# A hybrid encoder layer on eight cores: x handed in turned, and its norm multiplied in at evacuation

**Profile.** One profiled execution on the slowest core, in us unless ns is written; L12 is line 12 of the kernel. 1 busy time (PEld: TensorE's weight loads), 2 busy tenths in 40 slices (PEclk: granted clock), 3 DMA queues, 4 the chain that ended last, 5 costly groups with the idle time before them and its releaser, 6 DMA issues.

```text
span 504.8 us, 11524 instructions; the slowest of 8 cores (496.9 to 504.8 us)
## 1 busy us (share of the span) xinstructions
PE 446.4 (88%) x4856; PEld 359.8 (71%) x4856; DVE 228.5 (45%) x467; ACT 201.7 (40%) x393; POOL 58.8 (12%) x61
## 2 busy tenths in 40 slices
PE   4799999986998899977799989998489899998985
PEld 2699687865776667767678776777378799947951
DVE  3766086458336320678533333544553774311112
ACT  5851425584233105577442310523915323302212
POOL 1412443302103000230000202001000000000000
PEclk9999999999999959999699999998789999998999
DMA  8870221400101220132010200204894342198001
GB/s 226 258 234 20 82 84 42 104 23 5 42 3 31 58 84 1 42 126 84 3 43 3 55 35 5 80 2 125 245 332 156 106 131 77 63 294 311 0 1 42
DMA packets 13238, 46.19 MB, mean 92 GB/s; under 512 B 1601, under 2 KB 1793, under 8 KB 11650
## 3 DMA queue, kind: packets, MB, share of 16 engines
q1 hardware_dynamic: 12898, 44.40, 27.9%
q0 software_dynamic: 288, 1.05, 0.7%
HBM read 44.92 MB, written 0.52 MB: 90 GB/s over the span
## 4 chain that ended last, share of the span: by engine, by line
PE 69%; DVE 11%; ACT 10%; issue 4%; DMA 4%; POOL 1%; SPq 0%; DVEq 0%; ACTq 0%; POOLq 0%
PE bank L845 9%; PE bank L822 8%; PE bank L824 7%; PE bank L823 7%; PE bank L842 6%; PE units L857 5%; DMA wraw<-in_w_tiles 4%; ACT B L1291 3%; PE bank L1261 3%; PE bank L1170 3%; ACT A L1291 3%; PE bank L1204 2%; PE bank L857 2%; DVE A L1575 2%; PE bank L802 1%
## 5 line engine op out<-in xcount | busy, mean ns | idle before, releaser
L822 PE MATMUL bank<-act_hi,whi 128*128 128x512 f32 x176 | 77.6, 441 | 0.0
L824 PE MATMUL bank<-act_hi,wlo 128*128 128x512 f32 x176 | 70.5, 400 | 0.0
L823 PE MATMUL bank<-act_lo,whi 128*128 128x512 f32 x176 | 70.4, 400 | 0.0
L845 PE MATMUL bank<-h_own,loose 128*128 128x128 f32 (+1 forms) x288 | 50.8, 320 | 1.6 <-issue 1.6
L857 PE MATMUL units<-A 64*64 64x64 f32 x1504 | 42.7, 225 | 7.9 <-ACT A L1424 4.8
L749 POOL TENSOR_SCALAR whi<-wraw 128x512 fp32r<-128x512 f32 x26 | 19.7, 756 | 253.7 <-PE bank L824 214.9
L857 PEld LDWEIGHTS units<-A 64*64 64x64 f32 x1504 | 38.1, 138 | 14.5 <-ACT A L1424 7.1
L845 PEld LDWEIGHTS bank<-h_own,loose 128*128 128x128 f32 x288 | 42.6, 213 | 4.8 <-issue 2.4
L822 PEld LDWEIGHTS bank<-act_hi,whi 128*128 128x128 f32 x176 | 33.5, 190 | 12.0 <-issue 4.1
L824 PEld LDWEIGHTS bank<-act_hi,wlo 128*128 128x128 f32 x176 | 33.6, 191 | 8.1
L1291 ACT ACTIVATE A<-A 128x64 f32<-128x64 f32 (+4 forms) x64 | 32.6, 510 | 15.4 <-DMA A<-in_x 4.2
(11 more groups left out here) (281 smaller groups left out, 715.5 us busy)
## 6 DMA issues: line engine op xcount, KB each, us to landing
loose<-in_w_tiles SPq DMA_DIRECT2D x34, 512.0 KB, 3.6
wraw<-in_w_tiles SPq DMA_DIRECT2D x26, 256.0 KB, 2.6
A<-in_x SPq DMA_DIRECT2D x8, 512.0 KB, 9.6
w_out_sb<-in_w_out SPq DMA_DIRECT2D x4, 1024.0 KB, 13.7
wq_sb<-in_wq SPq DMA_DIRECT2D x4, 1024.0 KB, 11.8
wo_sb<-in_wo SPq DMA_DIRECT2D x4, 1024.0 KB, 21.1
rows<-in_mem POOLq DMA_DIRECT2D x1, 512.0 KB, 4.0
hxT<-in_mem POOLq DMA_DIRECT2D x1, 512.0 KB, 4.8
```

Source lines behind the costliest of these rows:

```text
L822: mm(bank, wh, act_hi[:, k, cols], start=k == 0, stop=False)
L823: mm(bank, wh, act_lo[:, k, cols], start=False, stop=False)
L824: ins = mm(bank, wl, act_hi[:, k, cols], start=False, stop=k == KT - 1)
L845: ins = mm(bank[:, 0:dst_cols(act)], w, act, start=k == 0, stop=k == KT - 1)
```

**Starting point.**

- runs of the kernel: 506.28 and 516.86 us, median 511.57 us
- profiled execution: 506.58 us; span of its slowest core 504.8 us
- granted TensorE clock, slowest core: 0.957 of full speed
- TensorE matmul (PE): busy 446.4 us, 88%
- TensorE weight load (PEld, overlaps): busy 359.8 us, 71%
- VectorE (DVE): busy 228.5 us, 45%
- ScalarE (ACT): busy 201.7 us, 40%
- GpSimd (POOL): busy 58.8 us, 12%
- bytes moved by DMA: 46.19 MB
- chain that ended last: PE 69%, DVE 11%, ACT 10%, issue 4%, DMA 4%

**Reference program.**

```python
h = rms_norm(x, norm_mix)                  # x * rsqrt(mean(x*x) + eps) * g
p = h @ w_in                               # 1024 -> 3904 columns, four groups
y_a = rwkv7_mixer(...)                     # r, k, v, xw, xa are shifted: m = p + (p_prev - p) * mu
y_b = conformer_conv_mixer(...)
y_c = hgrn2_mixer(...)
y_d = stick_breaking_mixer(...)
x = x + concat(y_a, y_b, y_c, y_d) @ w_out
hx, mn = rms_norm(x, norm_xattn), rms_norm(mem, norm_mem)
x = x + memory_cross_attention(hx, mn, wq, wk, wv, wo)
return rms_norm(x, norm_final)
```

**Modification.** X turned by the host, the norm applied at evacuation.

- x is handed in with the channel on the partition (`x[k*P:(k+1)*P, :]`), so no transposes of x are left. The core's own rows come once more as `own`, for the residual.
- Only the gain is multiplied in ahead of the split. The factor of each token (`rs`) is computed from squares that VectorE adds up over k and a matmul with 1/D that sums over partitions, and is multiplied in when a split tile leaves PSUM. VectorE does this where ScalarE did a copy.
- `xw` is computed in fp32 from the raw x, the two halves of the tokens into the two halves of the partitions of one bank, with its weights scaled by the gain.
- Three tiles (`rw 0 k`, `rw 0 v`, `s 0 k`) are computed k by k as the tiles of x arrive, in six banks.
- Split weights have three slots (two before), loose weights three (five before). The late transfers (`w_out`, residual, gains) are issued one at a time between the weight tiles.
- The order of the tiles and of all stages (`TILE_ORDER`, `MERGE`) is another.

```diff
-LOOSE_SLOTS = 5
+LOOSE_SLOTS = 3
+SPLIT_SLOTS = 3
+LATE_AFTER = 1
...
-FIRST_TILE = ("s", 0, "k")
-
-OPENING = [("xn", 0), ("xn", 1), ("xn", 2), ("xT", 0), ("xn", 3), ("xT", 1), ("xn", 4), ("xT", 2), 4, ("xn", 5),
-           ("xT", 3), 6, ("xn", 6), ("xT", 4), 6, ("xn", 7), ("xT", 5), 6, ("xT", 6), 6, ("xT", 7), 20]
+FIRST_TILES = (("rw", 0, "k"), ("rw", 0, "v"), ("s", 0, "k"))
+XW = ("xw",)
+
+OPENING = "x0 a0 x1 a1 x2 a2 x3 b0 b1 b2 b3 a3 b4 c0 a4 a5 c1 c2 a6 x4 x5 x6 x7 S c3 c4 a7 c5 b5 c6 c7 b6 b7"
...
 def schedule():
 
-    s = []
-    parts = [("part",) + t + (q, k) for q in range(3) for t in (("xw",), FIRST_TILE) for k in range(KT)]
...
+    s = [("sx", k) for k in range(KT)]
+    for stage in OPENING.split():
+        if stage == "S":
+            s += [("ss", h) for h in range(2)] + [("derive",), ("proj",) + XW + (0,), ("own",)]
+        elif stage[0] == "x":
+            s.append(("xwp", int(stage[1])))
         else:
...
+            s += [("piece",) + FIRST_TILES["abc".index(stage[0])] + (h, int(stage[1])) for h in range(2)]
+    s += [("proj",) + t + (h,) for t in FIRST_TILES for h in range(2)]
     s += mixer_order()
...
+        def ring_of(kind):
+            return {FIRST_TILES[1]: tn, FIRST_TILES[2]: rw, XW: rw}.get(kind, pj)
...
+            sp.dma_start(chn[:], chan).then_inc(sem("chan_loaded"), 16)
             load_x(0)
...
+            sp.dma_start(B[:, X_WXW, 0:HALF], w_xw).then_inc(sem("xw_loaded"), 16)
+            for n, kind in enumerate(FIRST_TILES):
+                for q in range(2):
+                    load_raw(kind, q)
+                    load_x(2 * n + q + 1)
+            load_x(KT - 1)
...
+            for n in loads:
                 load_w(n)
...
+                if late < 7 and free_at(n) >= late_at:
+                    load_late(late)
+                    late += 1
...
-            def xT(i):
-                if i == 0:
-                    gain()
-                    pe.wait_ge(sem("ident_loaded"), 16)
-                pe.wait_ge(sem("x_scaled"), i + 1)
-                transposed("xT", B[:, X_SCALED + i % 3, :], i, tn)
+            def xwp(k):
+
+                key = XW + (0,)
+                if k == 0:
+                    pe.wait_ge(sem("xw_scaled"), 1)
+                    rw.pe_open(pe, key)
+                pe.wait_ge(sem(f"x_loaded{k}"), 16)
+                for h, r in enumerate(heads):
+                    ins = mm(rw.bank(key)[r, :], wxw[:, k, :], A[:, k, hs(h)], start=k == 0, stop=k == KT - 1)
+                if k == KT - 1:
+                    rw.pe_post(ins, key)
+
+            def ss(h):
+
+                pe.wait_ge(sem("ss_ready"), 1)
+                bank = so.pe_open(pe, ("ss", h))
+                so.pe_post(mm(bank, B[:, X_ONES, 0:P], B[:, X_ACC, hs(h)], start=True, stop=True), ("ss", h))
...
-            def part(*a):
...
-                if k == 0:
-                    tn.wait_read(pe, ("xT", 2 * q + 1, 1))
...
+                done(act, av(act_hi[:, k, :], A[:, k, :], ACT.Identity, scale=c0("gx", k)), "x_hi")
+                if k >= 2:
+                    act.wait_ge(sem("sq_added"), k - 1)
+                done(act, av(B[:, X_SQ + k % 2, :], A[:, k, :], ACT.Square), "x_sq")
+
+            def ss(h):
+                act.wait_ge(sem("eps_set"), 1)
+                bank = so.rd_open(act, ("ss", h))
+                so.rd_done(act, av(rs[:, hs(h)], bank, ACT.Ln, bias=eps_ap(RMS_EPS)), ("ss", h))
+                exp(rs[:, hs(h)], rs[:, hs(h)], scale=-0.5, name="rs_ready")
...
-                    copy_out(pj, key, sb_in(kind[1], what)[:, hs(h)])
...
+            def sx(k):
+                dve.wait_ge(sem("x_hi"), k + 1)
+                stt(act_lo[:, k, :], A[:, k, :], c0("gx", k), act_hi[:, k, :].bitcast(F32), MUL, SUB, "x_split")
+                dve.wait_ge(sem("x_sq"), k + 1)
+                acc, new = B[:, X_ACC, :], B[:, X_SQ + k % 2, :]
...
+            def own():
+
+                dve.wait_ge(sem("rs_ready"), 2)
+                for k in range(KT):
+                    stt(h_own[:, k, :], A[:, k, T - OW:T], c0("gx", k), rs[:, T - OW:T], MUL, MUL,
+                        "own_ready" if k == KT - 1 else "dve_step")
...
+            def scaled_out(key, dst):
+                ring = ring_of(key[:-1])
+                bank = ring.rd_open(dve, key)
+                ring.rd_done(dve, V.tensor_tensor(dst, bank, rs[:, hs(key[-1])], MUL), key)
```

More of the change, by code:

```diff
@@ L65 @@
 TILE_ORDER = (
[4 rows of a table removed]
-) + tuple((w, j) for w in ("mk", "mv") for j in range(KT))
-TILE_KINDS = (("xw",), FIRST_TILE) + TILE_ORDER
-MERGE = (
[9 rows of a table removed]
[5 rows of a table added]
+)
+TILE_KINDS = FIRST_TILES + TILE_ORDER
+MERGE = (
[8 rows of a table added]
 def sb_units():
@@ L94, in unsplit @@
 def unsplit(kind):
-    return not (kind[0] == "xw" or kind[-1] in ("k", "v", "f", "i") and kind[0] in ("rw", "h", "s"))
+    return not (kind[-1] in ("k", "v", "f", "i") and kind[0] in ("rw", "h", "s"))
 def weight_columns(kind):
@@ L124, in last_half @@
 def last_half(kind):
-    return 0 if unsplit(kind) else 1
+    return 0 if kind == XW or unsplit(kind) else 1
 def mixer_chains():
@@ L178, in mixer_chains @@
         step(hgrn, ("hgate", i), proj("h", i, "f"), proj("h", i, "i"), proj("h", i, "q"), ("rfin", 0))
-        halves(hgrn, ("tok", "hv", i), lambda h: [proj("h", i, "i")])
+        halves(hgrn, ("tok", "hv", i), lambda h: [proj("h", q, w) for q in range(2) for w in "fi"])
         step(hgrn, ("hdiag", i), ("hgate", i))
@@ L224, in mixer_pieces, with placed_before @@
 def mixer_pieces():
-    pieces = [(t, 3, k) for t in (("xw",), FIRST_TILE) for k in range(KT)]
-    return pieces + [(t, h, k) for t in TILE_ORDER for h, k in piece_list(t)]
+    return [(t, h, k) for t in TILE_ORDER for h, k in piece_list(t)]
+def placed_before():
+    return [("proj",) + XW + (0,)] + [("proj",) + t + (h,) for t in FIRST_TILES for h in range(2)]
 def piece_needs(kind):
@@ L239, in mixer_order @@
     chains, pieces = mixer_chains(), mixer_pieces()
-    order, placed = [], set()
+    order, placed = [], set(placed_before())
     def put(stage, needs=()):
@@ L281, in tiles_of @@
 def tiles_of(sched):
-    return [tuple(a[:-1]) for name, *a in sched if name == "proj" and a[-1] == 0]
+    return [tuple(a[:-1]) for name, *a in sched if name == "proj" and a[-1] == 0 and a[0] != "xw"]
 def shape_constants():
@@ L455, in program @@
         loose_kinds = [t for t in tiles if unsplit(t)]
-        shift_list = [t for t in tiles if t[0] == "xw" or (t[0] == "rw" and t[2] in "rkv")]
+        shift_list = [XW] + [t for t in tiles if t[0] == "rw" and t[2] in "rkv"]
         shift_no = {t: n for n, t in enumerate(shift_list)}
@@ L461, in program @@
             a = tuple(a)
-            if name == "xT":
-                for q in range(2):
-                    tn.plan((name,) + a + (q,), reads=3 if a[0] >= TT - 2 else 2)
+            if name == "ss":
+                so.plan((name,) + a)
+            elif name == "xwp":
+                if a[0] == 0:
+                    rw.plan(XW + (0,))
             elif name == "mT":
@@ L470, in program @@
                     both = a[-3] == "gate" or (a[0], a[-3]) == ("h", "q")
[L471 to L474, removed]
+                    ring_of(a[:-2]).plan(a[:-1], reads=2 if both else 1)
             elif name == "lora":
@@ L616, in program @@
         hs = lambda h: slice(h * HALF, (h + 1) * HALF)
-        X_ONES, X_SCALED, X_GAIN = 0, 1, 4
-        X_JUNK, X_MCONST = 11, 12
+        X_SQ, X_ACC, X_WXW, X_ONES = 0, 2, 3, 4
+        X_MCONST, X_RS = 12, 16
         S_K, S_VT, S_V, S_E, S_AT = range(5)
@@ L624, in program @@
         carry = stat[:, 90:92]
-        mix_gain = units[:, :, :].rearrange("p h n -> p (h n)")
+        rs = A[:, X_RS, :]
+        wxw = B[:, X_WXW, 0:HALF].rearrange("p (k n) -> p k n", n=HD)
         rS, rC, ra, rkk, rVt, rBt, rKt, rTT, rP1 = 1, 2, 3, 5, 8, 9, 10, 11, 12
@@ L675, in load_w, with load_raw @@
                 for q in range(2):
[L676 to L681, removed]
-            load_x(0)
[L683 to L689, removed]
+                    load_raw(kind, q)
+            def load_raw(kind, q):
+                src = w_tiles[TILE_KINDS.index(kind)].rearrange("p (k n) -> p k n", n=P)
+                j = 2 * split_kinds.index(kind) + q
+                if j >= 2:
+                    sp.wait_ge(sem("w_split"), j - 1)
+                sp.dma_start(wraw[:, q], src[:, 4 * q:4 * q + 4]).then_inc(sem(f"w_loaded{q}"), 16)
+            sp.dma_start(chn[:], chan).then_inc(sem("chan_loaded"), 16)
+            load_x(0)
+            sp.dma_start(B[:, X_WXW, 0:HALF], w_xw).then_inc(sem("xw_loaded"), 16)
+            for n, kind in enumerate(FIRST_TILES):
+                for q in range(2):
+                    load_raw(kind, q)
+                    load_x(2 * n + q + 1)
+            load_x(KT - 1)
+            sp.dma_start(fcst[:], fconst).then_inc(sem("consts_loaded"), 16)
```

(164 more changed lines are left out.)

88 lines of the change are left out of this document (28 added, 60 removed), and 26 rows, old and new, of tables (MERGE, TILE_ORDER).

**Predicted.** TensorE, busy 88% of the span, was taken as the bound. From 506.6 us, 7 us from the opening and 2 us net from reordering, third slot and transfers gave about 498 us, 8 times in 10 between 487 and 509.

**After the run.** The kernel now needs 4.7% less time.

The changed kernel takes 483.44 us (median of 11 runs, 480.93 to 485.41). The ratio to the kernel before is 0.9528, with a 95% interval of 0.9487 to 0.957: about 24 us less. The ratios compare executions in which neither group of four cores (a die) was held back at a lower clock; of these, the kernel before took 506.19 to 509.05 us. The profiled execution took 484.22 us; the span of its slowest core is 482.4 us.

The account below looks back on a forecast made before the run.

Parts of the forecast that it names:

- what leaves TensorE: Opening: 64 transposes (11.3 us busy) and the gain's spreading (3.7 us) go; xw, 11.8 us, becomes 14.7 or 7.4 us.
- when the opening ends: New opening: starts near 7 us, 34.6 us of split matmuls, 9 to 16.5 us of fp32, ends near 55 to 62 us.
- when the old opening would have been that far: Opening of the kernel before: the old order would have the same tiles ready at about 65 us.
- the 7 us (3 to 10) of the sum: Opening: new end against old readiness saves 3 to 10 us, all on the path; 7 us taken.
- what follows: After the opening: the reordering, third split slot and late transfers one by one return 2 us net.
- The way to the other side: VectorE's queue holds banks and chain; TensorE waits 0.7 us more per 24 evacuations, again in chain: 518 us; slower over 2%: 0.09.

**Why the kernel got faster, and by more than was forecast.**

The forecast was 498 us, with a range of 487 to 509; the kernel took 483.4 us. The direction was right and the size too small: the time lies 3.6 us below the range.

**The main cause.** The kernel is 4.7% faster (ratio 0.9528, interval 0.9487 to 0.957) because TensorE, which bounds it, has less to do in the opening and waits less behind it. It has done as many matmuls as `xw` and the first three split tiles hold at 58.2 us and not at 71.8, 13.6 us sooner. Nearly all of that is work that is gone: up to there it was busy for 60.6 us before and 47.5 us after, and idle for 11.2 and 10.7 us. Behind it, TensorE has the same 385.8 us to do and idles 38.4 us and not 47.2, 8.8 us less. The two sum to the 22.4 us between the spans of the slowest cores, 504.8 and 482.4 us. They are not independent. The new order with the old opening took 502.05 us (ratio 0.9887). The new opening with the old order took 519.46 us (ratio 1.0211), slower than the kernel before. Both together gave 483.4 us. So the opening is worth 18.6 us with an order that fits it, and costs time with the old one.

**Why the order decides.** The new opening takes in the 32 pieces (short groups of matmuls) of the tiles `rw 0 k` and `rw 0 v`, and the last 16 pieces of `xw` and `s 0 k`. Those 48 used to run while the first recurrent chain waited for ScalarE and VectorE. With the changed kernel's own tiles and stages, but 48 pieces moved from between the chain's first stages to behind them, TensorE waited 7.2 us for VectorE's last evacuation and 8.8 us for ScalarE, the granted clock fell to 0.63 of full speed in the second half of that stretch, and the kernel took 505.99 us: all of the gain was gone. With the new opening and the old order these waits were 7.0 and 6.3 us. Spreading the remaining pieces evenly over the old order closed most of that gap, but TensorE idled 19.3 us between 100 and 180 us, and the time was 527.2 us. What helps in the new order beyond its cover of the first chain was not separated, and neither the third slot for split weights nor the evacuation by VectorE was tested by itself.

**Step: what leaves TensorE.** The forecast took away 64 transposes, 11.3 us busy, and the spreading of the gain. That held; neither is in the trace after, and `xw` with the sum of squares stands at 9.8 and 2.2 us. It gave `xw` 14.7 us if the two halves of the tokens run one after the other and 7.4 us if they overlap. They overlap: four of the eight k, 16 records, start at 39.05 us and the next matmul at 42.63 us, which is 0.90 us for two fp32 matmuls of 512 columns. The estimate for one was 0.92 us. The Trainium skill, TensorEngine Tiling (Array Packing), section Tiling Modes, says that with 64 columns the array gives two tiles that operate independently; the trace agrees, with 0.45 us a matmul.

**Step: when the opening ends.** The forecast said 55 to 62 us for the new one. It was 58.2 us, although TensorE started only at 8.98 us, since the scaled weights of `xw` waited 6.7 us for their transfer. The 144 split matmuls took 0.233 us each where the forecast had 0.24, read from 52 records of which eight were others. It allowed 4 us for a slow clock and gaps; the first split matmuls start 0.43 us apart until about 16 us and 0.23 us apart from 17.7 us on, while the granted clock of the page reads 1.00. The Trainium skill, TensorE: Matmul & The Clock Gate, Part 1, says that the default state is throttled and activity releases the throttle; the start at about half the rate behind 9 us of idling agrees with it.

**The step that failed first: when the old opening would have been that far.** The forecast said about 65 us, without a working. The tiles by quarters of the tokens ended at 49.4 us, and 96 matmuls of 512 columns at 0.233 us are 22.4 us more: 71.8 us. With the tiles in the new order behind the old opening they were done at 74.1 us. So the gain in the opening was 13.6 us and not the 7 us (3 to 10) of the sum. The forecast's own list of what leaves came nearer: 11.3 us of transposes and 11.8 us of `xw` go, 7.4 and 1.8 us come, which makes 13.9 us, beside 13.2 us less of busy time. That is in part luck, since it leaves out the 3.7 us of the gain's spreading and has `xw` at 7.4 us, which took 9.8.

**The step that failed second: what follows.** The forecast gave the reordering, the third slot and the transfers 2 us net. Behind the cut the idle time fell by 8.8 us; with the old opening the new order alone already took 6.2 us of idle time away. The forecast had no term for what the pieces had covered where they stood before, the 22.5 us that came back when only their cover was taken away. The transfers for the later stages (output weights, residual rows, gains) are the small part: with all seven in one block the kernel took 484.8 us, 1.4 us more, in overlapping intervals. The 24 evacuations take 692 ns each on VectorE, 16.6 us, where the forecast had 14 us; they did not reach the path, and there is no wait of TensorE on one of them in the changed kernel.

**The way to the other side.** The forecast named VectorE's queue, with evacuations behind long operations, as the strongest way to a slower kernel, at 518 us. Its sum does not come out: 0.7 us at each of 24 evacuations and as much again is 33.6 us, which gives 531 us on top of 498. In the changed kernel it does not happen. With the old order it did, in one wait rather than in 24: the lora matmuls waited 7.0 us for an evacuation that stood in VectorE's queue behind three others and two shifts (1.15 plus 2.16 us for the first of them), and that kernel took 519.46 us. That this came near the 518 us is luck: the wait is 7.0 us, and ScalarE's 6.3 us and the missing cover stand beside it.

**Three tiles at once.** With one tile beside `xw` while x arrives and the other two behind it, the kernel took 487.31 us. Holding three tiles open is worth about 4 us. The earlier start of the projection (8.98 us and not 18.2) is no gain beside the missing work: before, TensorE was busy for 9.2 of its first 18.2 us with the gain and transposes, and its idle time up to the cut is nearly the same. How the 13.2 us less of busy time divide between the transposes, the gain and the cheaper `xw` was not tested by runs.

**What to carry to other kernels.**

A piece of filler work that moves to the start of a kernel is missing where it used to cover a wait. When an opening is made denser, look at what its pieces stood between, and reorder what follows. Judge neither part alone, since here one alone gave 2.1% more time, the other 1.1% less, and both together 4.7% less. To price such a change, find in the old trace the moment at which the same matmuls are done, by counting them at the price of a full stretch, and compare idle time only behind that moment.

**What the runs showed of the hardware.**

Two fp32 matmuls of 128 by 64 weights and 512 columns each, into the two halves of the partitions of one bank, took 0.90 us together; the estimate for one alone, from two records of 0.23 us for 256 columns, is 0.92 us.

Idling of TensorE cost more than its length. In the kernel with its first stages uncovered, 16.0 us of idling between 58.2 and 100 us came with a granted clock of 0.82 and 0.63. Over the whole rest, TensorE idled about 18 us more than in the changed kernel and was busy for 6.3 us more with the same matmuls.

While the page gave a granted clock of 1.00, the first split matmuls of the changed kernel started 0.43 us apart and later ones 0.23 us apart.

An evacuation of 128 by 512 fp32 took 692 ns on VectorE, with a factor multiplied in, and 587 ns as a copy on ScalarE.
